# A decoder step on one core: the opening loads the gates' weights and the first slabs among the token tiles

## The chip, the core and the metric

The kernel runs on one core of one Trainium2 chip. The metric is device microseconds (us) of one execution, the median of three runs. TensorE is called PE, VectorE DVE, ScalarE ACT, GpSimd POOL; SyncE (SP) issues every DMA of the part told here. In profile rows PEld is PE's weight load, which overlaps its products.

## The reference, cut to what matters

One step of a two-layer decoder for 1024 prompt rows and 8 x 8 sample rows, 1088 token columns in all, model width 1024. Layer 0 is a gated delta rule; layer 1 attention and both MLPs follow and are not touched by the change. The part told here:

```
xf = rmsnorm(x, ln_mix[0])                  # rows of 1024
proj = xf @ w_in                            # 4 x 1024 columns q,k,v,z, then 16 columns b,a
qkv = silu(causal_conv(proj[..., :3072]))   # 4 taps, state_conv in front of the sample rows
beta = sigmoid(b)
g = -exp(a_log) * softplus(a + dt_bias)
cg = cumsum(g) in each chunk                # enters every head's decay
```

lam of layer 1 is one scalar from four rows of 64 numbers. All products are float32: each operand is split in a high part and the rest, and three products (hi x hi, lo x hi, hi x lo) are summed.

## The kernel before, in words

Activations lie transposed: 1024 features as 8 chunks of 128 partitions, 1092 columns for tokens (1088 and 4 of padding), worked in three groups of 364. Weights come as slabs of 1024 x 128. A slab has five steps, each released by a semaphore: SP loads it into one of two raw buffers (`load_slab`, L176), once the low part of the slab two before has been made; POOL multiplies it by the norm's gain (`scale_slab`, L183); ACT makes its high part (`hi_slab`, L189); DVE the low part (`lo_slab`, L193); PE multiplies (`slab_products`, L203): 8 chunks x 3 products x 3 column groups = 72 matmuls into PSUM banks 0 to 2.

Each engine has its instructions in one hand-written order. The opening, before:

- SP loads a unit matrix, four token tiles (128 rows each), then all small rows and constants, then the other five tiles as buffers come free. One semaphore counts the five constants, among them the unit matrix and the last one sent (`batch_mask`); PE and DVE wait for all five before their first tile.
- Nine token tiles: ACT squares and sums a tile (L344), PE transposes it in eight pieces (L305), ACT copies the high part (L349), DVE makes a diagonal of the sums (L376) and the low part (L382), PE spreads the sums over all partitions with a product of ones and the diagonal (L329). A tile's transposes wait for the low part of the tile two before.
- Then the small rows: gains (`params`, L313 and L353), conv weights (L315), lam (L318), the state of the convolution (24 transposes, L321).
- Only then does SP load the gates' weights (`w_ba`, 128 columns of which the last 16 count, L458) and the first slabs; POOL, ACT and DVE split slab 0 and then the gates' weights.
- The gates: 72 products (L481), times the norm's factor on DVE (L544), nine transposes back to tokens (L488), a chain of small DVE and ACT steps for beta and g, running sums of g by matmuls with triangular and full masks (34 matmuls of 8 columns, L493 and L496, and one of 64, L499), and the exponentials.
- After that the slabs of head 0 in four passes, q, k, v, z (`delta_first_window_*`), called slab 0 to slab 3 here. DVE takes each pass out of PSUM (`evacuate`, L1341), runs the four conv taps and makes the next slab's low part between taps 1 and 2. From slab 1 the first chunk is done group by group (`first_products`, L933), since it waits for the evacuation. Seven more heads and the other layers follow; each is paced by PE.

Of the kernel before, what the change touches and what calls it, by code (L numbers as in the profile page):

```python
# [14 lines left out]
F32 = mybir.dt.float32  # L15
# [102 lines left out]
def program(nc, x_prompt, x_sample, cache_k, cache_v, page_table, state_delta, state_conv,  # L118
# [104 lines left out]
    SROWS = mem.tensor("state_conv_rows", [NB * (TAPS - 1), CONVW])  # L223
# [36 lines left out]
    N_CONST, N_ROWS = 5, 17  # L260
# [3 lines left out]

    def start_sync(sp):
        def const(dst, a, name):
            sp.dma_start(dst, nc.inline_tensor(np.ascontiguousarray(a), name).ap()).then_inc(c_in, 16)

        const(IDENT[:, :], np.eye(P, dtype=np.float32), "c_ident")
        xs = x_sample.rearrange("b q d -> (b q) d")  # L270
        for t in range(U):
            if t == 4:
                const(ONES[:, :], np.ones((P, P), np.float32), "c_ones")
                rows = [(0, ln_mix[0]), (8, ln_mix[1]), (16, ln_mlp[0]), (24, ln_mlp[1]), (32, ln_kv)]
                for r, v in rows:
                    sp.dma_start(PROWS[r:r + KC, :], v.rearrange("(k c) -> k c", c=P)).then_inc(r_in, 16)
                sp.dma_start(PROWS[40:41, :], o_norm_a).then_inc(r_in, 16)
                sp.dma_start(PROWS[41:42, :], subln_b).then_inc(r_in, 16)
                for m in range(2):
                    c = slice(m * B_HD, (m + 1) * B_HD)  # L280
                    sp.dma_start(PROWS[42:43, c], k_norm.rearrange("(a c) -> a c", a=1)).then_inc(r_in, 16)
                    sp.dma_start(PROWS[43:44, c], q_norm_b).then_inc(r_in, 16)
                sp.dma_start(CROWS[:, :], conv_a[0].rearrange("w (r c) -> (w r) c", c=P)).then_inc(r_in, 16)
                sp.dma_start(SROWS[:, :], state_conv[0].rearrange("b w c -> (b w) c")).then_inc(r_in, 16)
                for n, v in enumerate((lam_q1, lam_k1, lam_q2, lam_k2)):
                    sp.dma_start(LROW[:, n // 2, n % 2, :], v).then_inc(r_in, 16)
                const(INC[:, :, :], causal_mask(), "c_inc")
                const(LMASK[:, :, :], level_masks(), "c_levels")
                const(BM[:, :], np.repeat(np.eye(NB, dtype=np.float32), NQ, 0), "c_batch")
            if t >= 4:  # L290
                sp.wait_ge(t_tr.sem, t_tr.at(t - 4))
                sp.wait_ge(t_ss.sem, t_ss.at(t - 4))
            w = tile_width(t)
            src = x_prompt[0, t * P:(t + 1) * P, :] if t < U - 1 else xs
            sp.dma_start(XIN[t % 4][0:w, :], src).then_inc(x_in[t % 4], 16)

    def start_tensor(pe):
        pe.wait_ge(c_in, 16 * N_CONST)
        for t in range(U):
            w = tile_width(t)  # L300
            pe.wait_ge(x_in[t % 4], 16 * (t // 4 + 1))
# [10 lines left out]
        pe.wait_ge(r_in, 16 * N_ROWS)  # L312
        nc.tensor.transpose(PS[:, 3, 0:44], PROWS[:, :], IDENT[0:44, 0:44]).then_inc(s_tr.sem, 1)  # L313
        pe.wait_ge(s_cp.sem, s_cp.at(0))
        nc.tensor.transpose(PS[:, 3, 0:96], CROWS[:, :], IDENT[0:96, 0:96]).then_inc(s_tr.sem, 1)  # L315
        pe.wait_ge(l_dv.sem, l_dv.at(4))
        pe.wait_ge(s_cp.sem, s_cp.at(1))
        nc.tensor.matmul(PS[:, 3, 0:2], ONES[0:1, :], LSC[:, 4:6], start=True, stop=True).then_inc(s_tr.sem, 1)  # L318
        pe.wait_ge(t_lo.sem, t_lo.at(U - 1))
        for r in range(24):  # L320
            mm = nc.tensor.transpose(PS[:, 4 + r // 12, (r % 12) * 24:(r % 12) * 24 + 24],  # L321
                                     SROWS[:, r * P:(r + 1) * P], IDENT[0:24, 0:24])
        mm.then_inc(s_tr.sem, 1)
# [12 lines left out]
    def start_scalar(act):  # L336
        exp_ln_set()
        for t in range(U):
            w = tile_width(t)
            act.wait_ge(x_in[t % 4], 16 * (t // 4 + 1))  # L340
# [7 lines left out]
            for half in range(2):  # L348
# [3 lines left out]
        act.wait_ge(s_tr.sem, s_tr.at(0))  # L352
        nc.scalar.activation(PAR[:, :], PS[:, 3, 0:44], ACT.Copy).then_inc(s_cp.sem, 1)  # L353
        act.wait_ge(s_tr.sem, s_tr.at(1))
        nc.scalar.activation(CW[:, :, :, :].rearrange("p a b c -> p (a b c)"), PS[:, 3, 0:96], ACT.Copy).then_inc(s_cp.sem, 1)
        act.wait_ge(l_dv.sem, l_dv.at(1))
        nc.scalar.activation(LSC[:, 2:4], LSC[:, 0:2], ACT.Exp).then_inc(l_ac.sem, 1)
        act.wait_ge(s_tr.sem, s_tr.at(2))
        nc.scalar.activation(LAM[:, :], PS[:, 3, 0:2], ACT.Copy).then_inc(s_cp.sem, 1)
        act.wait_ge(s_tr.sem, s_tr.at(3))  # L360
        nc.scalar.activation(SCT[:, :, :, :, :].rearrange("p s h b w -> p (s h b w)").rearrange("p (k c) -> p k c", k=2),
                             PS[:, 4:6, 0:288], ACT.Copy).then_inc(s_cp.sem, 1)

    def start_vector(dve):
# [4 lines left out]
        nc.vector.memset(PS[:, 2:4, WIDTH[2]:GRP], 0.0)  # L369
        nc.vector.memset(SSC[:, :], 0.0).then_inc(pads.sem, 1)  # L370
        dve.wait_ge(c_in, 16 * N_CONST)
        for t in range(U):
# [63 lines left out]
    mem = Region(a_lt)  # L436
# [9 lines left out]
    BMF = mem.tensor("batch_mask_full", [P, NB])  # L446

# [6 lines left out]
    def gates_sync(sp):  # L454
        sp.wait_ge(t_dg.sem, t_dg.at(U - 1))
        sp.wait_ge(s_cp.sem, s_cp.at(3))
        end = 4 * D + 2 * H
        sp.dma_start(WBR[:, :, :], w_in_a[0, :, end - P:end].rearrange("(k p) c -> p k c", p=P)).then_inc(gp, 16)  # L458
        sp.dma_start(ADT[:, 0, :], a_log[0, :].partition_broadcast(P)).then_inc(gp, 16)
        sp.dma_start(ADT[:, 1, :], dt_bias[0, :].partition_broadcast(P)).then_inc(gp, 16)  # L460
        bo = np.kron(np.eye(P // NQ), np.ones((NQ, NQ))).astype(np.float32)
        sp.dma_start(BO8[:, :], nc.inline_tensor(bo, "c_batch_ones").ap()).then_inc(gp, 16)
        bm = np.zeros((P, NB), np.float32)
        bm[:NS] = np.repeat(np.eye(NB, dtype=np.float32), NQ, 0)
        sp.dma_start(BMF[:, :], nc.inline_tensor(bm, "c_batch_mask").ap()).then_inc(gp, 16)
# [7 lines left out]
    def gates_tensor(pe):  # L473
# [3 lines left out]
        pe.wait_ge(s_cp.sem, s_cp.at(3))  # L477
# [17 lines left out]
        for u in range(U):
            nc.tensor.matmul(PS[:, 6, u * H:(u + 1) * H], ONES[:, :] if u < U - 1 else BO8[:, :], HSA[:, :, 0, u],  # L496
                             start=True, stop=True)
        pe.wait_ge(g_dve.sem, g_dve.at(11))
        nc.tensor.matmul(PS[:, 7, 0:H * NB], ONES[:, :], GZ[:, :, :].rearrange("p h b -> p (h b)"),  # L499
                         start=True, stop=True).then_inc(g_pe.sem, 1)  # L500

    def gates_scalar(act):
        act.wait_ge(g_pool.sem, g_pool.at(0))
        nc.scalar.activation(WBH[:, :, :], WBR[:, :, :], ACT.Copy).then_inc(g_act.sem, 1)

# [5 lines left out]
        nc.scalar.activation(RSTD[:, 0:T], RSTD[:, 0:T], ACT.Exp, scale=-0.5).then_inc(n_ln.sem, 1)  # L511
        act.wait_ge(g_dve.sem, g_dve.at(4))
# [7 lines left out]
        act.wait_ge(g_dve.sem, g_dve.at(13))  # L520
# [2443 lines left out]
```

## Time and profile before

| | us |
|---|---|
| median of three runs (3389.24 to 3392.11) | 3389.58 |
| the profiled execution | 3391.29 |
| its span in the trace | 3389.4 |
| PE busy in the span | 3260.3 |
| last product of slab 1 (start) | 109.25 |

The profiled execution is 1.7 us above the median; 1.9 us of it lie outside the span. Times in the rows count from the span's start.

### The profile page before, as it was taken

The numbers are of one execution on the slowest core, as the hardware profiler recorded it, in microseconds if no ns is written. First come the engines' busy times: TensorE is split into PE (matmuls) and PEld (weight loads), VectorE is DVE, ScalarE is ACT, GpSimd is POOL, SyncE is SP. The second block draws the span as 40 slices with busy tenths as digits, with TensorE's granted clock in tenths as the row PEclk, the third lists the DMA queues.
The fourth block names the chain that finished last, engine by engine and source line by source line (L and its number), as shares of the span: only waits on it lengthen the run. The fifth ranks groups of instructions, "written<-read, shape, count | busy, mean of one in ns | idle before, by whom it ended". The sixth has DMA issues, their size and how long they took to land. (4 is left out here: it accounts for less than half of the span.)

```text
span 3389.4 us, 56404 instructions
## 1 busy us (share of the span) xinstructions
PE 3260.3 (96%) x23807; PEld 3120.7 (92%) x23807; DVE 1512.1 (45%) x2295; ACT 1130.5 (33%) x2098; POOL 688.1 (20%) x549
## 2 busy tenths in 40 slices
PE   4999999999899999999999999999989999999998
PEld 4999989999799999999998888888879999999998
DVE  2565566665364222222235555555556222223222
ACT  3454455554422111111124444554442211111111
POOL 1212232312213221111113111111113311112210
PEclk7999999999799999999999999999989999999999
DMA  2110111110011111111112222222201111111111
GB/s 91 26 40 27 39 34 34 28 40 27 15 50 38 50 44 44 44 44 44 44 44 72 66 64 63 69 68 61 61 19 38 50 44 44 44 44 49 46 44 66
DMA packets 255556, 157.68 MB, mean 47 GB/s; under 512 B 10016, under 2 KB 252082, under 8 KB 255282
## 3 DMA queue, kind: packets, MB, share of 16 engines
q1 hardware_dynamic: 255306, 154.08, 15.7%
q8 instruction: 190, 3.11, 0.4%
q14 instruction: 60, 0.49, 0.0%
HBM read 133.39 MB, written 18.42 MB: 45 GB/s over the span
## 5 line engine op out<-in xcount | busy, mean ns | idle before, releaser
L203 PE MATMUL ps<-x_hi,w_hi 128*128 128x364 f32 (+1 forms) x2157 | 502.1, 341 | 0.6 <-DVE w_lo L193 0.6
L193 DVE TENSOR_TENSOR w_lo<-w_raw,w_hi 128x1024 fp32r<-128x1024 f32 x200 | 290.8, 1454 | 458.4 <-ACT w_hi L189 458.4
L189 ACT ACTIVATE w_hi<-w_raw 128x1024 fp32r<-128x1024 f32 x200 | 211.6, 1058 | 817.1 <-PE ps L203 597.1
L203 PE MATMUL ps<-x_lo,w_hi 128*128 128x364 f32 (+1 forms) x2157 | 475.5, 329 | 0.0
L203 PE MATMUL ps<-x_hi,w_lo 128*128 128x364 f32 (+1 forms) x2157 | 473.3, 328 | 0.0
L203 PEld LDWEIGHTS ps<-x_hi,w_hi 128*128 128x128 f32 x2157 | 370.0, 189 | 21.7 <-issue 5.3
L203 PEld LDWEIGHTS ps<-x_lo,w_hi 128*128 128x128 f32 x2157 | 373.7, 188 | 0.0
L203 PEld LDWEIGHTS ps<-x_hi,w_lo 128*128 128x128 f32 x2157 | 373.2, 188 | 0.0
L183 POOL TENSOR_TENSOR w_raw<-w_raw,params 128x1024 f32<-128x1024 f32 x120 | 236.2, 1971 | 615.9 <-DMA w_raw<-in_w_in_a 310.8
L1863 DVE TENSOR_TENSOR acc<-ps,acc 128x1092 f32<-128x1092 f32 x128 | 165.6, 1294 | 437.1 <-PE ps L203 437.1
L203 PE MATMUL ps<-hidden_hi,w_hi 128*128 128x364 f32 (+1 forms) x1536 | 339.2, 329 | 0.0
L203 PE MATMUL ps<-hidden_hi,w_lo 128*128 128x364 f32 (+1 forms) x1536 | 338.4, 328 | 0.0
L203 PE MATMUL ps<-hidden_lo,w_hi 128*128 128x364 f32 (+1 forms) x1536 | 338.3, 328 | 0.0
L1883 POOL TENSOR_TENSOR hidden_lo<-tmp,hidden_hi 128x1092 fp32r<-128x1092 f32 x64 | 163.1, 2548 | 793.6 <-ACT hidden_hi L1832 793.6
L203 PEld LDWEIGHTS ps<-hidden_lo,w_hi 128*128 128x128 f32 x1536 | 266.4, 189 | 0.0
L203 PEld LDWEIGHTS ps<-hidden_hi,w_hi 128*128 128x128 f32 x1536 | 266.2, 188 | 0.0
L203 PEld LDWEIGHTS ps<-hidden_hi,w_lo 128*128 128x128 f32 x1536 | 266.1, 188 | 0.0
L1830 ACT ACTIVATE tmp<-tmp 128x1092 f32<-128x1092 f32 x64 | 71.5, 1117 | 411.9 <-DVE tmp L1852 411.9
L1852 DVE SCALAR_TENSOR_TENSOR tmp<-ps,rstd 128x1092 f32<-128x1092 f32 x64 | 82.9, 1296 | 238.1 <-PE ps L203 230.0
L2120 PE MATMUL ps<-x_hi,w_hi 128*128 128x364 f32 (+1 forms) x504 | 175.7, 349 | 0.5 <-DVE mix L2636 0.5
L2120 PE MATMUL ps<-x_hi,w_lo 128*128 128x364 f32 (+1 forms) x504 | 165.2, 328 | 0.0
L2120 PE MATMUL ps<-x_lo,w_hi 128*128 128x364 f32 (+1 forms) x504 | 165.1, 328 | 0.0
(376 smaller groups left out, 5346.0 us busy)
## 6 DMA issues: line engine op xcount, KB each, us to landing
w_raw<-in_w_up SPq DMA_DIRECT2D x64, 512.0 KB, 3.9
w_raw<-in_w_down SPq DMA_DIRECT2D x64, 512.0 KB, 3.3
w_raw<-in_w_in_a SPq DMA_DIRECT2D x32, 512.0 KB, 4.1
w_raw<-in_w_kv SPq DMA_DIRECT2D x16, 512.0 KB, 3.8
cache_pages<-in_cache_k SPq DMA_DIRECT2D x128, 64.0 KB, 1.9
cache_pages<-in_cache_v SPq DMA_DIRECT2D x128, 64.0 KB, 1.9
x_in<-in_x_prompt SPq DMA_DIRECT2D x8, 512.0 KB, 4.0
state_sample<-in_state_delta SPq DMA_DIRECT2D x8, 512.0 KB, 4.1
```

Source lines behind the costliest of these rows:

```text
L183: nc.gpsimd.tensor_tensor(RAW[s.slot][:, :, :], RAW[s.slot][:, :, :], gain(g).unsqueeze(2).to_broadcast([P, KC, P]), ALU.mult).then_inc(w_ ...
L189: nc.scalar.activation(WH[s.slot][:, :, :], RAW[s.slot][:, :, :], ACT.Copy).then_inc(w_hi.sem, 1)
L193: nc.vector.tensor_tensor(WL[s.slot][:, :, :], RAW[s.slot][:, :, :], WH[s.slot][:, :, :].bitcast(F32), ALU.subtract).then_inc(w_lo.sem, 1)
L203: mm = nc.tensor.matmul(PS[:, bank + g, 0:WIDTH[g]], wt, x[:, k, g * GRP:g * GRP + WIDTH[g]], start=(k == 0 and t == 0), stop=(k == chunks ...
L1830: nc.scalar.activation(t, t, ACT.Square).then_inc(self.hid.sem, 1)
L1852: nc.vector.scalar_tensor_tensor(grouped(TMP[up][:, :]), banks(3 * op), 0.0, grouped(RSTD[:, :]), ALU.max, ALU.mult).then_inc(self.free.se ...
L1863: nc.vector.tensor_tensor(grouped(ACC[:, m, :]), banks(3 * ((op + a) % 2)), grouped(ACC[:, m, :]), ALU.add).then_inc(self.free.sem, 1)
L1883: nc.gpsimd.tensor_tensor(HID[par][1][:, s, :], TMP[up][:, :], HID[par][0][:, s, :].bitcast(F32), ALU.subtract).then_inc(self.lo.sem, 1)
L2120: mm = nc.tensor.matmul(PS[:, bank, 0:WIDTH[g]], w[s.slot][:, k, :], x[:, k, g * GRP:g * GRP + WIDTH[g]], start=(k == 0 and t == 0), stop= ...
```

## The change

Sixteen columns of gates, the same arithmetic, another order. The diff, cut to its core:

```diff
+        inline(IDENT[:, :], np.eye(P), "c_ident").then_inc(x_in[0], 16)
+        x_rows_in(sp, 0)
+        x_rows_in(sp, 1)
+        for r, v in ((0, ln_mix), (16, ln_mlp)):
+            sp.dma_start(PROWS[r:r + 16, :], v.rearrange("l (k c) -> (l k) c", c=P)).then_inc(r_in, 16)
...
+        x_rows_in(sp, 2)
+        x_rows_in(sp, 3)
...
+        x_rows_in(sp, 4)
+        load_in(sp, 0, 0)
+        x_rows_in(sp, 5)
...
+        x_rows_in(sp, 8)
+        load_in(sp, 0, 1)
+        inline(INC[:, :, :], causal_mask(), "c_inc").then_inc(c_in, 16)
...
     def start_tensor(pe):
-        pe.wait_ge(c_in, 16 * N_CONST)
...
+            if t == 3:
+                pe.wait_ge(r_in, 16 * N_ROWS)
+                nc.tensor.transpose(PS[:, 3, 0:44], PROWS[:, :], IDENT[0:44, 0:44]).then_inc(s_tr.sem, 1)
...
+            if t == 3:
+                act.wait_ge(s_tr.sem, s_tr.at(0))
+                nc.scalar.activation(PAR[:, :], PS[:, 3, 0:44], ACT.Copy).then_inc(s_cp.sem, 1)
+            elif t == 6:
+                act.wait_ge(g_pool.sem, g_pool.at(0))
+                nc.scalar.activation(WBH[:, :, :], WBR[:, :, :], ACT.Copy).then_inc(g_act.sem, 1)
...
+            if t == 6:
+                gates_split_vector(dve)
...
+        prompt = HSA[:, :, 0, 0:U - 1].rearrange("p h u -> p u h")
+        nc.tensor.matmul(PS[:, 5, 0:(U - 1) * H], INC[:, 0, :], prompt, start=True, stop=True)
+        nc.tensor.matmul(PS[:, 5, last], INC[:, 3, :], sample, start=True, stop=True)
+        nc.tensor.matmul(PS[:, 6, 0:(U - 1) * H], ONES[:, :], prompt, start=True, stop=True)
+        nc.tensor.matmul(PS[:, 6, last], BO8[:, :], sample, start=True, stop=True)
...
             for k in range(KC):
+                if s == 0 and k == 3:
+                    gates_to_token_tensor(pe)
+                if s == 1 and k == 1:
+                    gates_sums_tensor(pe)
...
+        evacuate(dve, 0, 0)
+        gates_sums_vector(dve)
+        for s in range(1, 4):
...
     def delta_all_tensor(pe):
         gates_tensor(pe)
+        start_rows_tensor(pe)
         delta_first_window_tensor(pe)
...
     def delta_all_gpsimd(pool):
+        gates_gpsimd(pool)
         scale_slab(pool, Slab(0), G_MIX0)
```

The unit matrix counts with the first tile's semaphore, and ones are set by DVE instead of loaded. The gains are one of nine DMAs (before 17 with the other rows) that stand behind the second tile; their transpose and copy stand behind tile 3. The gates' weights are sent behind tile 3 and lie in another place of the work area; POOL scales them first, ACT and DVE split them behind tile 6. Conv rows, the state's rows (now 4 x 24 rows of 768, six transposes), `a_log`, `dt_bias` and lam's rows are sent among tiles 5 to 8, the masks after slab 1, and one semaphore counts these 16. `start_rows_*` hold the transposes of conv weights and state and lam's product. Slab 1 is split on ACT and DVE before the gates' chain.

The order on PE around the gates' products (`w_ba`) shows where the small rows went. Before, from the last two sums of squares on:

```order
L329 MATMUL ps<-diag_77,ones 128x128
L329 MATMUL ps<-diag_76,ones 128x64
L313 MATMUL ps<-ident,param_rows 128x44
L315 MATMUL ps<-ident,conv_rows 128x96
L318 MATMUL ps<-lam_scalars,ones 128x2
L321 MATMUL ps<-ident,state_conv_rows 128x24 x24
L481 MATMUL ps<-x_hi,w_ba_hi 128x364 x2
```

Now, the same place:

```order
L326 MATMUL ps<-ident,x_in_65 128x64 x8
L350 MATMUL ps<-diag_77,ones 128x128
L350 MATMUL ps<-diag_76,ones 128x64
L501 MATMUL ps<-x_hi,w_ba_hi 128x364 x2
L501 MATMUL ps<-x_hi,w_ba_hi 128x360
L501 MATMUL ps<-x_lo,w_ba_hi 128x364 x2
```

The products follow the last sum directly. On PE from the end of those products to slab 0 (`w_hi_54`), before:

```order
L481 MATMUL ps<-x_hi,w_ba_lo 128x364 x2
L481 MATMUL ps<-x_hi,w_ba_lo 128x360
L488 MATMUL ps<-ident,ba_features 128x128 x8
L488 MATMUL ps<-ident,ba_features 64x128
L493 MATMUL ps<-head_scalars_all,inc 128x8 x9
L496 MATMUL ps<-head_scalars_all,ones 128x8 x8
L496 MATMUL ps<-head_scalars_all,batch_ones 128x8
L499 MATMUL ps<-g_by_batch,ones 128x64
L203 MATMUL ps<-x_hi,w_hi_54 128x364 x2
```

Now:

```order
L501 MATMUL ps<-x_hi,w_ba_lo 128x364 x2
L501 MATMUL ps<-x_hi,w_ba_lo 128x360
L339 MATMUL ps<-ident,conv_rows 128x96
L342 MATMUL ps<-ident,state_conv_rows 128x96 x6
L344 MATMUL ps<-lam_scalars,ones 128x2
L203 MATMUL ps<-x_hi,w_hi_54 128x364 x2
```

The whole chain of the gates has left this place; the rows stand there. Its running sums on PE are now inside slab 1 (`w_hi_55`):

```order
L967 MATMUL ps<-x_hi,w_lo_57 128x364
L518 MATMUL ps<-head_scalars_all,inc 128x64
L519 MATMUL ps<-head_scalars_all,inc 128x8
L520 MATMUL ps<-head_scalars_all,ones 128x64
L521 MATMUL ps<-head_scalars_all,batch_ones 128x8
L524 MATMUL ps<-g_by_batch,ones 128x64
L203 MATMUL ps<-x_hi,w_hi_55 128x364 x2
```

Four matmuls stand in place of 18, with the product by batches as the fifth; the nine transposes (now L509) stand before chunk 3 of slab 0.

## Rows read from the trace of the kernel before

**Rows 1.** The page, busy time of each engine over the whole span

```profile
PE 3260.3 (96%) x23807; PEld 3120.7 (92%) x23807; DVE 1512.1 (45%) x2295; ACT 1130.5 (33%) x2098; POOL 688.1 (20%) x549
```

**Rows 2.** Stretches: us, PE, PEld, DVE, ACT, POOL busy, PEclk, DMA, GB/s

```profile
4.00:5.00 1.00, 0.00 (x0) 0.00 (x0) 0.00 (x0) 0.00 (x0) 0.00 (x0) 1.00 1.00 406
44.00:46.00 2.00, 0.00 (x0) 0.00 (x0) 0.00 (x0) 0.00 (x0) 0.63 (x1) 0.50 1.05 317
40.00:50.00 10.00, 0.00 (x0) 0.00 (x0) 1.61 (x1) 1.90 (x2) 4.63 (x3) 0.50 0.55 155
```

**Rows 3.** Timeline of PE: start, us, what, count, idle before and releaser

```profile
13.29 3.30 PE L305 MATMUL ps<-ident,x_in 128*128 128x128 f32 x16 [13.29 <-DMA batch_mask<-c_batch]
...
34.40 2.73 PE L321 MATMUL ps<-ident,state_conv_rows 24*128 24x24 f32 x24
53.09 1.28 PE L481 MATMUL ps<-x_hi,w_ba_hi 128*128 128x364 f32 x3 [15.97 <-DVE w_ba_lo L539]
...
66.41 0.65 PE L481 MATMUL ps<-x_hi,w_ba_lo 128*128 128x364 f32 x3
68.61 1.20 PE L488 MATMUL ps<-ident,ba_features 128*128 128x128 f32 x9 [1.56 <-DVE ba_features L544]
74.38 4.01 PE L493 MATMUL ps<-head_scalars_all,inc 128*128 128x8 f32 x18 [4.56 <-DVE head_scalars_all L563]
...
82.50 1.25 PE L203 MATMUL ps<-x_hi,w_hi 128*128 128x364 f32 x3
...
97.75 0.41 PE L933 MATMUL ps<-x_hi,w_hi 128*128 128x364 f32 x1 [0.72 <-DVE conv_in_prompt L1341]
...
109.25 0.66 PE L203 MATMUL ps<-x_hi,w_lo 128*128 128x364 f32 x3
...
140.90 2.19 PE L751 MATMUL ps<-ident,head_scalars 128*128 128x128 f32 x18
```

**Rows 4.** Timeline of ACT in the opening

```profile
5.38 1.06 ACT L344 ACTIVATE sq_token<-x_in 128x1024 f32<-128x1024 f32 x1 [3.36 <-DMA x_in<-in_x_prompt]
...
32.51 0.21 ACT L353 ACTIVATE params<-ps 128x44 f32<-128x44 f32 x1 [0.55 <-PE ps L313]
...
49.16 1.06 ACT L504 ACTIVATE w_ba_hi<-w_ba_raw 128x1024 fp32r<-128x1024 f32 x1 [0.80 <-POOL w_ba_raw L470]
```

**Rows 5.** Timeline of DVE in the opening

```profile
31.99 0.76 DVE L382 TENSOR_TENSOR x_lo<-ps,x_hi 128x256 fp32r<-128x256 f32 x2
...
50.32 2.72 DVE L539 TENSOR_TENSOR w_ba_lo<-w_ba_raw,w_ba_hi 128x1024 fp32r<-128x1024 f32 x1
...
74.36 0.23 DVE L564 TENSOR_TENSOR g_by_batch<-head_scalars_all,batch_mask_full 128x64 f32<-128x64 f32 x1
...
85.28 1.23 DVE L193 TENSOR_TENSOR w_lo<-w_raw,w_hi 128x1024 fp32r<-128x1024 f32 x1
...
109.94 0.98 DVE L1341 TENSOR_TENSOR conv_in_prompt<-ps,rstd 128x364 f32<-128x364 f32 x2 [4.51 <-PE ps L203]
```

**Rows 6.** Timeline of POOL

```profile
49.08 2.88 POOL L183 TENSOR_TENSOR w_raw<-w_raw,params 128x1024 f32<-128x1024 f32 x1
...
185.13 1.90 POOL L183 TENSOR_TENSOR w_raw<-w_raw,params 128x1024 f32<-128x1024 f32 x1 [19.48 <-DMA w_raw<-in_w_in_a]
```

**Rows 7.** Timeline of DVE beside the second of these

```profile
185.25 2.33 DVE L1317 TENSOR_SCALAR q_t<-conv_in_prompt,conv_w_head 128x1024 f32<-128x1024 f32 x1
```

**Rows 8.** Timeline of SP, one small row's DMA

```profile
5.66 0.26 SPq L277 DMA_DIRECT2D param_rows<-in_o_norm_a  x1
```

**Rows 9.** DMA issues: count, KB each, us to landing

```profile
x_in<-in_x_prompt SPq DMA_DIRECT2D x8, 512.0 KB, 4.0
```

**Rows 10.** Stretches: us, PE busy, granted clock (PEclk), DMA, GB/s

```profile
57.00:58.00 1.00, 1.00 (x8) 0.99 0.00 0
76.00:77.00 1.00, 1.00 (x7) 0.50 0.00 0
87.00:88.00 1.00, 1.00 (x6) 0.63 0.29 47
```

More of the change, by code:

```diff
@@ L259, in program @@
     pads = Steps(nc, "pads_set_and_gate_features")
-    N_CONST, N_ROWS = 5, 17
+    N_CONST, N_ROWS = 16, 9
     def tile_width(t):
         return P if t < SEQ // P else NS
-    def start_sync(sp):
[L266 to L295, printed above, removed]
@@ L351, in start_scalar, with start_rows_scalar @@
             ins.then_inc(t_hi.sem, 1)
[L352 to L355, printed above, removed]
+            if t == 3:
[4 more added lines that the diff above has]
+                nc.scalar.activation(WBH[:, :, :], WBR[:, :, :], ACT.Copy).then_inc(g_act.sem, 1)
+    def start_rows_scalar(act):
         act.wait_ge(l_dv.sem, l_dv.at(1))
         nc.scalar.activation(LSC[:, 2:4], LSC[:, 0:2], ACT.Exp).then_inc(l_ac.sem, 1)
[L358 to L362, printed above, removed]
+        hi_slab(act, Slab(1))
+        act.wait_ge(s_tr.sem, s_tr.at(1))
+        nc.scalar.activation(CW[:, :, :, :].rearrange("p a b c -> p (a b c)"), PS[:, 3, 0:96], ACT.Copy)
+        tails = SCT[:, :, :, :, :].rearrange("p s h b w -> p (s h) (b w)").rearrange("p (q c) r -> p c q r", q=4)
+        for c in range(6):
+            rows = PS[:, 3, (c + 1) * 96:(c + 2) * 96] if c < 2 else PS[:, 7, (c - 2) * 96:(c - 1) * 96]
+            ins = nc.scalar.activation(tails[:, c], rows.rearrange("p (q r) -> p q r", q=4), ACT.Copy)
+        ins.then_inc(s_cp.sem, 1)
+        nc.scalar.activation(LAM[:, :], PS[:, 7, 384:386], ACT.Copy).then_inc(s_cp.sem, 1)
     def start_vector(dve):
@@ L394, in start_vector @@
             nc.vector.tensor_scalar(LSC[:, c:c + 1], LSC[:, 6:7], -LAM_INIT, sign, ALU.add, ALU.mult).then_inc(l_dv.sem, 1)
+        lo_slab(dve, Slab(1))
     mem = Region(work_at)
@@ L452, in program @@
     g_dve = Steps(nc, "gate_vector")
[L454 to L465, printed above, removed]
     def gates_gpsimd(pool):
         pool.wait_ge(s_cp.sem, s_cp.at(0))
-        pool.wait_ge(gp, 80)
+        pool.wait_ge(gp, 16)
         nc.gpsimd.tensor_tensor(WBR[:, :, :], WBR[:, :, :],
@@ L565, in gates_vector, with gates_sums_vector, step @@
                                      BMF[:, :].unsqueeze(1).to_broadcast([P, H, NB]), ALU.mult))
+        for i in range(2):
+            nc.vector.memset(RP[i][:, 0:TAPS - 1], 0.0)
+        for i in range(3):
+            nc.vector.memset(QKV[i][:, T:UW], 0.0)
+        step(nc.vector.memset(QD[:, T:UW], 0.0))
+        assert n[0] == 13, n[0]
+    def gates_sums_vector(dve):
+        n = [13]
+        def step(ins):
+            gate_step(dve, n[0], ins)
+            n[0] += 1
         dve.wait_ge(g_pe.sem, g_pe.at(2))
@@ L571, in gates_vector @@
         step(nc.vector.tensor_scalar(HSA[:, :, 0, :], HSA[:, :, 0, :], -1.0, None, ALU.mult))
-        nc.vector.memset(HSA[NS:P, :, 0, U - 1:U], NEG)
-        for i in range(2):
-            nc.vector.memset(RP[i][:, 0:TAPS - 1], 0.0)
-        for i in range(3):
-            nc.vector.memset(QKV[i][:, T:UW], 0.0)
-        step(nc.vector.memset(QD[:, T:UW], 0.0))
-        assert n[0] == 16, n[0]
+        step(nc.vector.memset(HSA[NS:P, :, 0, U - 1:U], NEG))
+        assert n[0] == 17, n[0]
     a_ev = Steps(nc, "conv_in_ready", 4)
@@ L682, in delta_first_sync @@
     def delta_first_sync(sp):
-        for s in range(4):
+        for s in range(2, 4):
             load_in(sp, 0, s)
@@ L1124, in delta_first_window_scalar @@
     def delta_first_window_scalar(act):
-        for s in range(4):
+        for s in range(1, 4):
             hi_slab(act, Slab(s + 1))
@@ L1394, in delta_first_window_vector @@
     def delta_first_window_vector(dve):
+        dve.wait_ge(s_cp.sem, s_cp.at(1))
         conv_weights(dve, 0)
-        for s in range(4):
-            if s > 0:
-                conv_tap(dve, None, 0, s - 1, 0)
-                conv_tap(dve, None, 0, s - 1, 1)
+        evacuate(dve, 0, 0)
+        gates_sums_vector(dve)
+        for s in range(1, 4):
+            conv_tap(dve, None, 0, s - 1, 0)
+            conv_tap(dve, None, 0, s - 1, 1)
             lo_slab(dve, Slab(s + 1))
-            if s > 0:
-                conv_tap(dve, None, 0, s - 1, 2)
-                conv_tap(dve, None, 0, s - 1, 3)
+            conv_tap(dve, None, 0, s - 1, 2)
+            conv_tap(dve, None, 0, s - 1, 3)
             if s == 2:
@@ L1553, in delta_all_vector @@
         lo_slab(dve, Slab(0))
+        start_rows_vector(dve)
         gates_vector(dve)
```

111 lines of the change are left out of this document (70 added, 41 removed).

## The prediction

> **What bounds the kernel now.** I read the page first, then stretches of the span, then the timelines of PE, ACT, SP, DVE and POOL over the first 110 us, last the granted clock. PE is busy for 3260.3 of 3389.4 us [rows 1]: what the other engines do costs time only where PE stands still or runs slowly, and most of that is in the opening. From 40 to 50 us PE does nothing at all, while the transfers run at 155 GB/s on average [rows 2]. PE's timeline gives the milestones [rows 3]: first transposes at 13.29, gates' products from 53.09 to 67.06 (66.41 + 0.65), nine transposes from 68.61, running sums from 74.38, slab 0 from 82.50 to 97.03 (97.75 less the 0.72 of idle), slab 1 from 97.75 to 109.91. From slab 2 on both kernels have the same order, so I compare the end of slab 1 and carry the difference to the end of the program.
>
> The start: ACT squares the first tile at 5.38, when it lands [rows 4], yet PE begins 7.91 us later. Its releaser there is the DMA of the batch mask, the last constant that SP sends [rows 3]. The tiles then take 19.46 us, from 13.29 to DVE's last low part at 32.75 [rows 5]. The 20.3 us up to 53.09 are small rows, the load of weights that starts only then, and the splits. From 67.06 to 82.50, 15.44 us, PE waits for the gates' chain or does its small matmuls.
>
> **The change part by part.**
>
> *The start and the tiles.* The first tile needs its own DMA and the unit matrix only, so PE can begin at 5.38 instead of 13.29. Two ACT instructions come into the loop, whose pace ACT sets: the gains' copy, 0.21, and the high part of the gates' weights, 1.06 [rows 4]. DVE's low part of these weights (1.23 when alone, as for a slab in [rows 5]) and a memset stand behind tile 6, beside ACT's work on tiles 7 and 8; I cost them at nothing because the two further low parts come after ACT's copies anyway; if that cover is gone, 1.4. Products could start at 5.38 + 19.46 + 0.21 + 1.06 = 26.1.
>
> Two things speak for later. The first 16 transposes took 3.30 us [rows 3], 0.21 each, when PE began; a tile and its sums at this pace take more than a tile's 2.16 us (19.46 / 9), so PE may hold the loop back for a tile or two: 0 to 2 us. And POOL now scales three slabs inside the loop. Rows show what that does: DVE's low part of the gates' weights, at 50.32, took 2.72 instead of 1.23, and ended 1.1 after POOL's slab, which itself took 2.88 [rows 5, 6]. At 185.25 a DVE TENSOR_SCALAR with one operand in SBUF took 2.33, since POOL had started a slab 0.12 before for 1.90 [rows 6, 7]. The diagonals of the loop are such TENSOR_SCALARs, and so is each exposed to a wait of up to 1.9 us; the loop leaves DVE some half microsecond a tile to make it up. Three waits less that slack: POOL costs 0 to 4 us. The Trainium skill (SBUF — State Buffer, section Who interferes with whom) says that DVE and GpSimd take a shared port pair by an exclusive lock, whoever issues first, and that a one-source instruction in a two-port mode falls under it; the trace agrees with the 2.33 us, and by this rule every diagonal that meets a slab waits: three whole waits would make the sum 5.7 us worse instead of the 0.9 used next. I take 0.9 for both together, near the lower end, because ACT sets the pace and POOL has three slabs against nine tiles. Start of the products: 27.0, and 53.09 - 27.0 = **26.1 saved**.
>
> *The transfers* that feed this. SP now sends nine small rows before tiles 2 and 3. At some 0.3 us each [rows 8] and 4.0 us to land [rows 9], tile 2, issued near 5.0, lands near 9.0 and is wanted at 5.38 + 2 x 2.16 = 9.7. Before tile 6, 4.6 MB are in the queue (six tiles, two slabs, rows); at 406 GB/s, as between 4 and 5 us, that is 11.3 us, at the 317 of the slabs' loads [rows 2] 14.5, from about 2.5 us on; with its own 1.3 to 1.7 tile 6 is in between 15.1 and 18.7, and is wanted at 18.6. Free as I take it; if every transfer is as slow as a slab and the 2.7 us come on top that a tile needs to land beyond its 1.3 of transfer, it is 2.7 late.
>
> *The gates' products.* 72 matmuls took 13.97 us, beginning at the lower level of the clock: it was granted 0.50, the 1.2 GHz level, between 40 and 50 us [rows 2] and stood at 0.99 in the stretch 57 to 58 [rows 10], after four microseconds of products. At 76 us, among small matmuls, it was back at 0.50 [rows 10]. In the changed kernel PE again has little to do in the last four microseconds before its products, with DVE splitting the weights. I take the same 13.97, a difference of **0**; slab 1's 72 products, all at 2.4 GHz, took 12.16 [rows 3], so a clock that holds saves 1.8 more, and one that rises as late as in slab 0 (87 to 88, five microseconds after its start) costs 0.6.
>
> *Between products and slab 0* 15.44 us go. The whole DVE and ACT chain, from 69.81 to 74.59 [rows 3, 5], now runs beside slab 0, whose last five chunks (7.5 us) follow the transposes; and its second half, with the exponentials, beside slab 1. What comes in is seven transposes and lam's product. The 24 old transposes took 2.73 [rows 3], 0.11 each, so 0.8; lam's two matmuls at 4.01 / 18 = 0.22 each [rows 3]: together 1.3 (the new ones are wider; twice that is the upper end). ACT's seven small copies behind them have slab 0 as cover, 1.4 us if not. **14.1 saved.**
>
> *Slab 0* took 14.53, 2.4 more than slab 1, because the clock was down until 87 to 88 [rows 10]; the preceding 36 small matmuls without a pause had not raised it. Now products at full speed precede it: 12.16, and 1.20 for the nine transposes inside [rows 3]. **1.2 saved.**
>
> *Slab 1* gets the five sums. Each is two matmuls in the trace (18 records for nine instructions [rows 3]), so ten: at 2.19 / 18 = 0.12 us, as the broadcasts at 140.90 ran at 2.4 GHz [rows 3], 1.2; at 0.22, 2.2. I take **1.3 lost**. DVE then takes the sums and waits for five exponentials before the conv taps, by an estimate 3.6 us later than before (first chunk 1.5, sums 1.3, eight small steps of 0.23 each as at 74.36 [rows 5], less the 1.1 in which it still evacuates); it used to sit idle 4.51 us for the end of slab 1 [rows 5], and slab 1 is 1.3 longer: 2.2 remain, so slab 2 does not wait.
>
> The sum: 26.1 + 0 + 14.1 + 1.2 - 1.3 = 40.1 us. The profiled execution took 3391.29, 1.9 outside its span, which does not change: 3351.2. It lay 1.7 above the median of the runs, 3389.58, so the median to expect is **3349.5**.
>
> **The rivals.**
>
> *Late inputs and POOL's port.* Tiles, weights and slabs share one queue, and the loop has no second source of work. If tile 6 is 2.5 us late and the diagonals lose another 2.5, the products start at 32 and the time is 3354.5. For it: the two measured waits behind POOL, and 4.6 MB ahead of a tile. Against: POOL's slabs meet only three of nine tiles, and weights are sent 10 us ahead of their use.
>
> *The gates' chain stays on the path.* PE can't do its sums before DVE has made g. Five chunks, the 0.72 and the first chunk give 9.7 us, the chain took 4.8. Should DVE be held up by more than 4.9, or the taps by more than 2.2, PE waits in slab 1 or before slab 2: a whole chain, 4.8, gives 3354.3. This is also how the change would fail to do what it says.
>
> *The clock stays at 1.2 GHz.* Small matmuls now stand between, in and after the large products. If these breaks keep the granted clock at 0.50, as it stood at 76 us among small matmuls [rows 10], each pass of 12 us takes 12 us more; it decides from the fourth pass on, 4 x 12 = 48 against 40.1: 3397. For it: the clock was low at 40 to 50 and at 76 us, where PE had nothing or only small matmuls. Against: both streams of large products brought it up in four to five microseconds, and the breaks now are 1.2 to 1.3 us long and not idle.
>
> **How the numbers follow.** The forecast's own range is 3345 to 3352.5: clock up at the products (-1.8), no loss in the loop (-0.9) and a slow start gone, against 0.6 of later clock and 0.9 + 1.3 for small matmuls at twice the price; it has 0.70. Late inputs and the port 0.17, the chain 0.06, mixtures that keep less than 33 us 0.04, the clock staying low 0.03. With the first two rivals the range is **3345 to 3357**. A change under 0.2%, 6.8 us, can't be told from none here. Faster by more: 0.95; within: 0.02; slower: 0.03.
>
> **What would show it.** Right: the first transposes near 5.4; gates' products from 26 to 28 us with no wait for DVE beyond tile 8; rows directly behind, no wait before slab 0 (near 42) or before the sums; slab 1 ending at 69 to 71; a DVE gap of about 2 us before the end of slab 1. Wrong: a tile's ACT square released by its DMA; diagonals of 1 us and more beside a slab on POOL; PE idle inside slab 0 or 1; a granted clock of 0.50 beyond 35 us. The prediction would be wrong as a whole if the end of slab 1 came forward by 40 us and the end of the program did not.

## The result, and the profile after

The changed kernel takes 3354.78 us (median of four, 3351.49 to 3367.51), the kernel before in the same round 3390.85: a ratio of 0.9903, interval 0.9885 to 0.9921. That is faster by 36 us. The forecast was 3349.5. The median lies 5.3 above it: outside the forecast's own range of 3345 to 3352.5, and inside the wider one, to 3357, that takes in the first two rivals. With two repeats below there are twelve executions of the changed kernel, from 3350.3 to 3367.5, median 3353.7.

The page, busy time over the span of 3354.6 us (answers to [rows 1]):

```profile
PE 3249.9 (97%) x23761; PEld 3112.1 (93%) x23761; DVE 1511.4 (45%) x2296; ACT 1130.7 (34%) x2103; POOL 686.8 (20%) x549
```

PE's timeline in the opening (answers to [rows 3]):

```profile
4.84 1.54 PE L326 MATMUL ps<-ident,x_in 128*128 128x128 f32 x6 [4.84 <-DMA x_in<-in_x_prompt]
...
16.26 1.09 PE L326 MATMUL ps<-ident,x_in 128*128 128x128 f32 x8 [1.54 <-DMA x_in<-in_x_prompt]
...
20.33 1.93 PE L326 MATMUL ps<-ident,x_in 128*128 128x128 f32 x8 [2.76 <-DMA x_in<-in_x_prompt]
...
27.73 0.79 PE L350 MATMUL ps<-diag,ones 128*128 128x128 f32 x2 [2.20 <-DVE diag L405]
...
29.83 1.25 PE L501 MATMUL ps<-x_hi,w_ba_hi 128*128 128x364 f32 x3
...
43.26 0.66 PE L501 MATMUL ps<-x_hi,w_ba_lo 128*128 128x364 f32 x3
43.76 0.25 PE L339 MATMUL ps<-ident,conv_rows 96*128 96x96 f32 x1
...
44.74 0.76 PE L203 MATMUL ps<-x_hi,w_hi 128*128 128x364 f32 x3
...
58.65 0.40 PE L967 MATMUL ps<-x_hi,w_hi 128*128 128x364 f32 x1 [0.72 <-DVE conv_in_prompt L1379]
...
60.22 0.39 PE L518 MATMUL ps<-head_scalars_all,inc 128*128 128x64 f32 x2
...
61.26 0.74 PE L203 MATMUL ps<-x_hi,w_hi 128*128 128x364 f32 x3
...
71.28 0.66 PE L203 MATMUL ps<-x_hi,w_lo 128*128 128x364 f32 x3
```

PE starts with the first tile. Inside the loop it stands still twice for a tile's DMA and once for a diagonal, and else for about half a microsecond at a time; from 29.83 to the end of slab 1 it has no wait but the 0.72 it had before. The sums take 1.04 (60.22 to 61.26). ACT's squares of the same two tiles, tiles 5 and 6, and its copy of tile 6 (answers to [rows 4]):

```profile
16.23 1.06 ACT L365 ACTIVATE sq_token<-x_in 128x1024 f32<-128x1024 f32 x1 [0.16 <-DMA x_in<-in_x_prompt]
...
20.31 1.06 ACT L365 ACTIVATE sq_token<-x_in 128x1024 f32<-128x1024 f32 x1 [1.84 <-DMA x_in<-in_x_prompt]
...
22.29 1.09 ACT L370 ACTIVATE x_hi<-ps 128x512 fp32r<-128x512 f32 x2 [0.83 <-PE ps L326]
```

Tile 6 was sent late. SP issues its DMAs in order, and seven of small rows stand between tile 5 and tile 6 (SP's timeline, to be read with [rows 8]; the last line is tile 6):

```profile
10.52 0.44 SPq L299 DMA_DIRECT2D conv_rows<-in_conv_a  x1
10.99 1.68 SPq L302 DMA_DIRECT2D state_conv_rows<-in_state_conv  x4
12.71 0.35 SPq L303 DMA_DIRECT2D a_log_dt<-in_a_log  x1
13.11 0.43 SPq L304 DMA_DIRECT2D a_log_dt<-in_dt_bias  x1
13.64 0.37 SPq L271 DMA_DIRECT2D x_in<-in_x_prompt  x1
```

Its buffer, tile 2's, was free from about 11, when ACT and PE had read that tile. Tile 6 landed 6.6 us after it was sent, near 20.2. While it was on its way the queue moved little, and behind it PE's granted clock had fallen (stretches, columns as in [rows 2]):

```profile
17.00:18.00 1.00, 0.57 (x6) 0.38 (x3) 0.96 (x2) 1.00 (x4) 0.90 (x1) 1.00 0.23 69
18.00:19.00 1.00, 0.00 (x0) 0.00 (x0) 0.50 (x1) 0.47 (x1) 0.00 (x0) 1.00 0.92 373
21.00:23.00 2.00, 2.00 (x11) 2.00 (x11) 0.28 (x1) 1.17 (x4) 0.00 (x0) 0.50 1.16 236
```

DVE, two diagonals of the loop and the evacuation behind slab 1 (answers to [rows 5]), and then POOL (answers to [rows 6]):

```profile
21.49 0.28 DVE L405 TENSOR_SCALAR diag<-ident,sum_sq_token 128x128 f32<-128x128 f32 x1 [1.70 <-ACT sq_token L365]
26.14 1.53 DVE L405 TENSOR_SCALAR diag<-ident,sum_sq_token 128x128 f32<-128x128 f32 x1
...
71.97 0.98 DVE L1379 TENSOR_TENSOR conv_in_prompt<-ps,rstd 128x364 f32<-128x364 f32 x2 [2.11 <-PE ps L203]
```

```profile
25.11 2.48 POOL L183 TENSOR_TENSOR w_raw<-w_raw,params 128x1024 f32<-128x1024 f32 x1 [7.21 <-DMA w_raw<-in_w_in_a]
```

A diagonal takes 0.28 alone and 1.53 when it starts 1.03 behind a slab on POOL. The second one is tile 7's; DVE has no pause from there to the products, so this wait is on their path.

Where the 40.1 us went, in the two profiled executions:

| | before | after | ahead by | forecast |
|---|---|---|---|---|
| gates' first product | 53.09 | 29.83 | 23.3 | 26.1 |
| end of slab 1 | 109.91 | 71.94 | 38.0 | 40.1 |
| end of the last product | 3368.88 | 3331.83 | 37.05 | 40.1 |
| end of the span | 3389.4 | 3354.6 | 34.8 | 40.1 |

So 2.1 are missing in the opening, 0.9 go on the way, and 2.2 behind the last product, while the output is written: there the same step waits 1.63 in the kernel before and 3.81 in the changed one (ACT's timeline of each):

```profile
3381.95 0.60 ACT L2914 ACTIVATE y_rows<-ps 128x512 f32<-128x512 f32 x1 [1.63 <-DMA out<-y_rows]
```

```profile
3347.05 0.60 ACT L2953 ACTIVATE y_rows<-ps 128x512 f32<-128x512 f32 x1 [3.81 <-DMA out<-y_rows]
```

Stretches of the changed kernel there (columns as in [rows 2]), and its DMA view from 3343 to 3344 (queue, packets, MB, share; then the issue with its us to landing):

```profile
3343.00:3344.00 1.00, 0.79 (x8) 0.58 (x7) 0.35 (x1) 0.24 (x1) 0.00 (x0) 1.00 1.09 410
...
3346.00:3347.00 1.00, 0.00 (x0) 0.00 (x0) 0.00 (x0) 0.00 (x0) 0.00 (x0) 1.00 0.07 29
```

```profile
q8 instruction: 1, 0.02, 10.9%
issues: line engine op xcount, KB each, median us to landing
out<-y_rows SPq DMA_DIRECT2D x1, 512.0 KB, 4.8
```

A load of instructions stands among this tile's packets, and the tile lands after 4.8 us instead of the 2.6 that is the median of its kind in the kernel before; at the end a share of 0.07, about one of the 16 engines, is still moving.

### The profile page after: what moved, and what is told of

It is laid out like the page before. It is cut to its first block and busy times, and to the rows that moved or that the text cites. A ratio compares the mean times of both kernels' runs of the same rounds, so it can differ in the third digit from the quotient of the medians.

```text
span 3354.6 us, 56314 instructions
## 1 busy us (share of the span) xinstructions
PE 3249.9 (97%) x23761; PEld 3112.1 (93%) x23761; DVE 1511.4 (45%) x2296; ACT 1130.7 (34%) x2103; POOL 686.8 (20%) x549
## 3 DMA queue, kind: packets, MB, share of 16 engines
q8 instruction: 190, 3.11, 0.4%
```

## The experiments

**The opening: e3, e5, e7, e4, e8.**

e3 sends tiles 4 to 6 before slab 0, and the conv's and the state's rows behind slab 1:

```diff
         x_rows_in(sp, 4)
+        x_rows_in(sp, 5)
+        x_rows_in(sp, 6)
         load_in(sp, 0, 0)
-        x_rows_in(sp, 5)
+        x_rows_in(sp, 7)
+        x_rows_in(sp, 8)
+        load_in(sp, 0, 1)
...
-        x_rows_in(sp, 6)
...
-        x_rows_in(sp, 7)
-        x_rows_in(sp, 8)
-        load_in(sp, 0, 1)
```

> Tiles 4, 5 and 6 are sent before slab 0, and the conv rows, the state's rows, a_log, dt_bias and lam's rows only after the last tile and slab 1. In the changed kernel ACT waited 0.16 us for tile 5 and 1.84 for tile 6, and PE's eight transposes of tile 6 then took 1.93 instead of 1.06. Theory C (late inputs make the 2.8 us by which the gates' products start later than 27.0): no tile is waited for by ACT beyond tile 0, and products start at 26.5 to 27.8 instead of 29.8; slab 1 ends 2 to 3 us earlier, at 69 to 70. Rival D (POOL's port is what delays the loop): products start within 1 us of 29.8, with a diagonal of 1.5 us and more behind tile 6. Total 3348 to 3356 by C, with the clock's variation in it.

Tile 6's issue on SP, and the first product on PE:

```profile
11.56 0.33 SPq L271 DMA_DIRECT2D x_in<-in_x_prompt  x1
```

```profile
27.01 0.73 PE L501 MATMUL ps<-x_hi,w_ba_hi 128*128 128x364 f32 x3 [0.32 <-DVE x_lo L411]
```

Products start at 27.01 and slab 1 ends at 68.71. ACT waits for no tile behind the first; PE waits 1.53 for tile 7, of which ACT feels 0.24. In the seven traces that share the changed kernel's opening (the first one, e1, e4, e6, e8, e11, e12) the products start between 28.32 and 30.00, so the lateness of the tiles was most of the missing start. Two causes of it are taken away here at once, and no run parts them. Tile 5, sent at 9.04 behind slab 0, took 7.2 us to land in the changed kernel; sent at 9.55 ahead of the slab it takes 5.1. Tile 6 was sent at 13.64 behind the seven rows and took 6.6; here it is sent 2.1 earlier and takes 5.4. The total is 3356.93 (3353.24 to 3360.64), just above the expected 3348 to 3356, ratio 0.9906 (0.9889 to 0.9922): the 3.2 us of the opening don't show in it.

e5 is e3 with slab 1 behind the masks, so that POOL scales it after the loop:

```diff
-        load_in(sp, 0, 1)
...
         inline(BMF[:, :], bm, "c_batch_mask").then_inc(c_in, 16)
+        load_in(sp, 0, 1)
```

> The changed kernel with tiles 4 to 6 sent before slab 0, as in e3, and slab 1 sent only behind the masks, so that POOL scales it after the loop of tiles. Theory C (late tiles and POOL's port made up the 2.8 us by which the gates' products came late): with one slab less on POOL inside the loop the products start between 26.0 and 27.0 (27.01 in e3), no diagonal of the last three tiles takes more than 0.6, slab 1 ends between 67.5 and 68.8. Rival: the tiles' own pace sets the start, and it stays at 27.0 to 27.4. Theory A (granted clock later in the program falls elsewhere in each execution): the rest behind slab 1 lies anywhere from 3279 to 3283, the median from 3349 to 3356, so the gain of 1 us or less can't be told from e3 and the changed kernel in the total.

The start is at 26.52, as expected, and the last three tiles' diagonals take 0.24 to 0.29. Slab 1 ends at 68.92, a little later than expected: the gates' products took 14.39 here against 13.69 in e3. Behind it 3286.4 us follow, more than the expected 3283; the median is 3353.55. One diagonal earlier in the loop, tile 5's, met a slab, on DVE and beside it on POOL:

```profile
17.86 1.89 DVE L405 TENSOR_SCALAR diag<-ident,sum_sq_token 128x128 f32<-128x128 f32 x1
```

```profile
17.77 1.90 POOL L183 TENSOR_TENSOR w_raw<-w_raw,params 128x1024 f32<-128x1024 f32 x1 [1.18 <-DMA w_raw<-in_w_in_a]
```

It began 0.09 after POOL and ended 0.08 after it. By the Trainium skill (SBUF — State Buffer, section Who interferes with whom) the engine that comes second waits for the whole of the other's instruction; this row agrees. Yet the products came earlier than in e3, so a wait of this length is largely taken up so early in the loop. e10 below has the same opening, without this wait (its diagonal took 0.28):

```profile
26.08 0.74 PE L501 MATMUL ps<-x_hi,w_ba_hi 128*128 128x364 f32 x3 [0.54 <-DVE x_lo L411]
```

So the port's part is some 0.5 (e3 to e5) to 0.9 (e3 to e10), in single traces, and the late tiles' is the rest, 1.3 to 3.0 in the seven traces.

e7 is the kernel before, with the unit matrix on the first tile's semaphore and ones by DVE:

```diff
-        const(IDENT[:, :], np.eye(P, dtype=np.float32), "c_ident")
+        sp.dma_start(IDENT[:, :], ...).then_inc(x_in[0], 16)
...
-                const(ONES[:, :], np.ones((P, P), np.float32), "c_ones")
```

> The kernel before with one edit: the unit matrix counts with the first tile and ones are set by DVE, so that PE need not wait for the five constants. By the prediction's step on the start all of the wait of 7.91 us is saved: first transposes near 5.4, the gates' products 7.5 to 8.0 earlier than before (45.1 to 45.6), slab 1's end between 101.9 and 102.6. Rival (tiles 4 to 8, sent behind the small rows, then come late): 3 to 7 us saved, with ACT's squares of tiles 4 to 6 released by their DMA, slab 1's end between 103 and 107.

```profile
14.89 1.11 PE L303 MATMUL ps<-ident,x_in 128*128 128x128 f32 x8 [1.90 <-DMA x_in<-in_x_prompt]
...
46.44 1.27 PE L481 MATMUL ps<-x_hi,w_ba_hi 128*128 128x364 f32 x3 [16.23 <-DVE w_ba_lo L539]
```

PE starts 8.15 earlier and the products 6.65; tile 4, now wanted earlier, is waited for. Slab 1 ends at 102.76, 7.15 earlier, between the two theories. The other 16.6 of the 23.3 us by which the changed kernel's products come forward are the rows moved behind them and the loads moved ahead; that is read from the timelines, and no run undoes it alone.

e4 puts the gates' transposes and sums before slab 0 again:

```diff
         start_rows_tensor(pe)
+        gates_to_token_tensor(pe)
+        gates_sums_tensor(pe)
         delta_first_window_tensor(pe)
```

> Only the place of the gates' chain is undone: the nine transposes and the five sums stand before slab 0 again, everything else as in the changed kernel. Theory: PE now waits for DVE's factor (1.3 us from the end of the products, 0.8 of it beside the rows), and for the chain of 4.8 us from the transposes to g, and the clock may fall in that gap; slab 0 starts 8 to 9 us later than in the changed kernel (44.7 us to 53), its products cost 0 to 2.5 more for the clock, and inside slabs 0 and 1 2.1 us less stand: slab 1 ends 6 to 9 us later, at 78 to 81. Rival: the chain was already hidden beside other work and slab 1 ends within 2 us of 71.9.

```profile
44.68 1.20 PE L509 MATMUL ps<-ident,ba_features 128*128 128x128 f32 x9 [0.57 <-DVE ba_features L570]
50.44 0.69 PE L518 MATMUL ps<-head_scalars_all,inc 128*128 128x64 f32 x2 [4.56 <-DVE head_scalars_all L589]
```

Slab 1 ends at 79.41, 7.5 later, as expected: hiding the chain is worth what its 4.56 of wait and the small matmuls at 1.2 GHz cost. The median, 3365.12, is 11.4 above that of the twelve; in the trace 3282.2 us lie behind slab 1, no more than the changed kernel itself takes there (3279.5 to 3285.5), so only the 7.5 can be put down to the chain.

e8 undoes the edit on the sums alone, 18 instructions for four:

```diff
-        nc.tensor.matmul(PS[:, 5, 0:(U - 1) * H], INC[:, 0, :], prompt, start=True, stop=True)
...
+        for u in range(U):
+            nc.tensor.matmul(PS[:, 5, u * H:(u + 1) * H], INC[:, 0 if u < U - 1 else 3, :], HSA[:, :, 0, u],
```

> The changed kernel with the running sums as 18 instructions of 8 columns in place of 4, at the same place inside slab 1; the diff's edit on the sums alone undone. By the prediction's price, 0.12 us a matmul in two passes each: 28 more matmuls, 3.4 us, so that the sums take 4.0 to 4.8 instead of 1.04 and slab 1 ends 3 to 4 us later than in the changed kernel (75 to 76). Rival (in a stream at 2.4 GHz a matmul of 8 columns is limited by its weight load, about half of it hidden): 1 to 2 us, slab 1's end 73 to 74. Rival 2 (the breaks of small matmuls lower the granted clock for slab 1): 5 us and more.

```profile
59.87 2.07 PE L516 MATMUL ps<-head_scalars_all,inc 128*128 128x8 f32 x18
...
64.20 1.25 PE L203 MATMUL ps<-x_hi,w_hi 128*128 128x364 f32 x3
65.26 1.11 PE L203 MATMUL ps<-x_lo,w_hi 128*128 128x364 f32 x3
```

The sums, in the trace 36 matmuls of 8 columns (18, 16 and 2, not the 34 named ahead) and two of 64, take 4.33 instead of 1.04, 0.11 each and near the price. Behind them three products take 1.11 instead of 0.66, until 67.1: the granted clock is 0.50 from 64 to 67, as in the second rival, for 1.4 us more. Slab 1 ends at 76.30, 4.4 later and a little above the expectation. One execution took 3353.64: nothing of it is seen in the total.

**What varies behind the opening: e1, e2, e6, e9, e10.** e1 and e2 repeat the two kernels unchanged:

> The changed kernel once more, nothing edited. In its first trace slab 1 ends at 71.9 us, 38.0 earlier than before, but the program ends only 34.8 earlier: 3.2 us were given back behind slab 1. Theory A: they went to stretches in which the granted clock stood at 0.50, which fall elsewhere in each execution; then slab 1 ends again at 70 to 74 us, the time from there to the end of the span differs from the first trace's 3282.7 by 1 to 10 us, and the difference is about half the difference in microseconds spent at 0.50. Theory B: the change itself makes a later place slower by 3 us; then the time behind slab 1 is again 3282 to 3284 and the same stretch is longer than before. Median of five rounds: A 3350 to 3358.

> The kernel before once more, for a second trace of it. Theory A: slab 1 ends at 109 to 112 us as before, and the time from there to the end of the span differs from the first trace's 3279.5 by more than 1 us, by about half of the difference in time at a granted clock of 0.50. Theory B: the time behind slab 1 is 3279 to 3280 again, since nothing in this kernel was changed.

e1: 3353.03, span less slab 1's end 3279.5 against 3282.7 in the first trace, as theory A has it. e2: 3389.37, and 3279.1 against 3279.5: here theory A missed, and theory B's 3279 to 3280 came true. For its length, what varies most is the last head's scan, where PE has only small matmuls (times from its first product to the first one of the next layer's slabs, with the mean granted clock, from a row of stretches each):

| | scan, us | clock |
|---|---|---|
| before, e2, e7 | 48.8, 47.9, 47.9 | 0.53, 0.58, 0.57 |
| changed: first, e1, e12 | 44.4, 46.9, 48.7 | 0.65, 0.60, 0.54 |
| e3, e5, e8 | 46.6, 48.8, 46.8 | 0.58, 0.54, 0.62 |
| e4, e11 | 42.5, 40.6 | 0.74, 0.74 |
| e6, e9, e10 (filled) | 40.1, 40.0, 40.0 | 0.98, 0.98, 0.97 |

The stretch behind the scan, up to the last product, takes 2420.9 (e11) to 2436.2 us (e9). Added up from the granted clock, the fourteen traces have 54.0 to 90.3 us at 0.50 there, and on a straight line through them each of these goes with 0.43 us more; no trace lies more than 1.9 us off it.

e6 fills it:

```diff
+                elif not (s == 1 and k < 2):
+                    ...
+                    for f in range(4):
+                        nc.tensor.matmul(PS[:, f % 3, 0:364], XH[:, 0, 0:P], XH[:, 1, 0:364], start=True, stop=True)
```

> The changed kernel, opening as it is, with four products of 128x364 in each of 22 places of the last head's scan, where PE otherwise does only small matmuls; their results are not used. Theory A (the 34 to 51 us at a granted clock of 0.50 in this scan cost time, and their varying length makes part of what the total varies by): the stretch at 0.50 there shrinks to under 10 us, a scan step goes from 3.84 to about 2.6 us, the program is 6 to 14 us shorter than the changed kernel: a median of 3339 to 3348, and the rest behind slab 1 is 3266 to 3275. Rival A2 (the scan is paced by the hand-over between PE, ACT and DVE, the clock costs nothing there): no shorter; with 88 products of 0.15 us in front of the scan's own, 0 to 8 us longer, 3352 to 3362.

One step of the scan (two of its first rows) in the third trace of the changed kernel, and in e6:

```profile
867.50 0.77 PE L902 MATMUL ps<-v_scaled,inverse_t 128*128 128x128 f32 x2 [0.53 <-DVE state L1333]
...
871.33 0.77 PE L902 MATMUL ps<-v_scaled,inverse_t 128*128 128x128 f32 x2 [0.53 <-DVE state L1333]
```

```profile
868.36 0.46 PE L902 MATMUL ps<-v_scaled,inverse_t 128*128 128x128 f32 x2
...
870.97 0.46 PE L902 MATMUL ps<-v_scaled,inverse_t 128*128 128x128 f32 x2
```

3.83 against 2.61 a step: the clock sets the scan's pace, and the large products beside the small ones cost less than it gives back. The median is 3348.18 (3343.45 to 3349.65, the trace being of the fastest), ratio 0.9880 (0.9863 to 0.9896), just above theory A's.

e9 puts the same fill into the kernel before:

> The kernel before with the 88 products of e6 in the last head's scan; their results are not used. Theory A (the scan's time goes with its time at a granted clock of 0.50, whatever the opening does): the scan goes from 48.8 and 47.9 to about 40 us, the median from 3390.4 to 3382 to 3386. Then e6 less this kernel is the change's worth with the scan's part of the variation out: 36 to 40 us, by the prediction 40.1. Rival (the opening moves what the later stretches cost, and before's scan loses nothing): 3388 to 3392, and a difference of 42 us or more.

The scan took 40.0, but the median is 3386.79, between theory A's and the rival's, and the ratio 0.9994 (0.9985 to 1.0002): no gain that can be told. The trace is of the slowest of its twelve executions, 8.9 above their median. In it 2436.2 us lie between scan and last product, 90.3 of them at 0.50, against 2426.6 and 2428.0 with 70.5 and 72.3 in the two traces of before. So a stretch at 1.2 GHz that is taken away at one place can come back in the attention part, where PE pauses often; what decides that, no run here shows. The medians of e9 and e6, from two rounds, lie 38.6 apart, within theory A's 36 to 40.

e10 is e5 with the fill:

> e5 and e6 in one kernel: tiles 4 to 6 before slab 0, slab 1 behind the masks, and 88 products in the last head's scan, whose results are not used. Both theories: slab 1 ends at 68.5 to 69.5. Theory A: the scan takes about 40 us and the rest behind slab 1 is 3268 to 3276; with the 2 to 3 us of the opening below e6's 3348.2 the median is 3342 to 3348. Rival (the opening's 2 to 3 us are lost in what varies later, as in e3 and e5): no different from e6, 3347 to 3350.

Slab 1 ends at 67.80, earlier than expected, and 3277.8 us follow it, more than theory A's 3276. The median is 3343.29 (3337.78 to 3347.33), ratio 0.9860 (0.9842 to 0.9879): the lowest median measured, as theory A has it, though its interval meets e6's.

**The end: e11, e12.** e11 adds waits to the changed kernel, e12 is the changed kernel again:

```diff
     def start_tensor(pe):
+        for i in range(60):
+            pe.wait_ge(pads.sem, pads.at(0))
...
+        if g is None:
+            for i in range(60):
+                pe.wait_ge(d_wc.sem, d_wc.at(h))
```

> The changed kernel with 120 more waits on PE, all for semaphores long reached: 60 before the first tile, where PE stands idle, 60 behind the last head's scan, where it stands idle for 5.67 us. They change nothing but the place of later instructions in PE's stream. Theory D (the 2.2 us at the very end came from a load of PE's instructions that falls among the output's transfers; it stands at a fixed count of instructions, 256 from the one before, which is 20 us of products): 120 instructions more move it 8 to 10 us ahead, out of the last 21 us of the program, and the time from the last product to the end goes from 22.0 and 22.8 back to 20.5 to 20.7; before slab 1's end nothing changes by more than 0.5 us. Rival (the output's transfers vary by themselves): 22 us or more again as likely as not, wherever the load falls.

> The changed kernel a third time, unchanged. Theory D: the load falls again 11 to 17 us before the end, among the output's transfers, and the time from the last product to the end is 21.9 to 22.9. Rival: it varies by itself, and can be 20.6 with the load in the same place. Theory A: the rest behind slab 1 less this last part varies by up to 4 us again (3260.9 to 3259.9 less 2.3 in the first two), the median lies between 3350 and 3356.

(The two figures at the end of e12's text should read 3259.9 and 3257.5; the third is 3263.0.) Where the load stands, in e11 from 3313.9 to 3315, before the last product ends at 3316.42, and in e12 from 3339 to 3340, 6 us behind its last product:

```profile
q8 instruction: 1, 0.02, 6.7%
```

```profile
q8 instruction: 1, 0.02, 5.9%
```

From the last product to the end e11 took 20.57, e12 22.54, as theory D said. Slab 1 ended at 69.85 in e11, 0.4 before e12's and 2.1 before the first trace's, so the expected half microsecond didn't hold against that one. In all fourteen traces: six have such a load among the output's transfers and take 21.95 to 22.81; eight have none there and take 20.55 to 20.61. Before's two are among the eight, the changed kernel's three among the six. The queue made 190 loads of 3.11 MB in the program, 16.4 KB each, one per 250 of PE's matmuls and weight loads; the Trainium skill (Runtime: NRT & Kernel Launch, section Instruction fetch mechanics) says blocks of 16 KiB or 256 instructions, fetched over a DMA queue at a cost that is mostly hidden. The size agrees; in the six traces the cost isn't hidden, since it falls on the output. Medians of 3354.34 (e11, 3338.76 to 3363.57) and 3355.77 (e12, 3350.71 to 3361.39) can't tell 2 us apart.

## Why the prediction was right, and where it was not

*Right.* PE starts with the first tile (4.84, forecast 5.4). The gates' products took 14.1 with the same rise of the clock in them (13.97), the rows 0.82 (1.3), slab 0 13.2 (13.36), the sums 1.04 (1.3); DVE still stood 2.11 before slab 1's end (2.2), so the chain is hidden, and e4 shows what it costs in the open. The clock held: no rival that makes the change slower came near.

*The step that failed* is the start of the products at 27.0: they began at 29.83, 28.62 and 29.39 in three traces. In it, tile 6 was taken as free. Its landing, 15.1 to 18.7, was worked out from the bytes in the queue and not from when SP could send it: SP reached it at 13.64, behind seven rows that took it 3 us, although the same price, some 0.3 us a row, had been set for the nine rows ahead of tile 2. It landed near 20.2, within the bound of 2.7. In the first trace ACT, which sets the loop's pace, waited 0.16 and 1.84 for tiles 5 and 6, and 0.83 for PE, whose transposes of tile 6 took 1.93 instead of 1.09 with the granted clock at 0.50 (21 to 23 us) after it had stood still; these make the 2.8. In e1 tile 5, behind slab 0, was the late one (0.90), in e12 tile 6 (0.66). e3 gives the time back by the order of the transfers alone. The 0.9 set down for PE's pace and POOL's port was right in size: without late tiles e3 starts at 27.01, and with no diagonal held up either, e10 at 26.08, where the prediction had 26.1 without any loss. The rival of late inputs thus was the case in mechanism, about half in size: 2.8 of its 5.0; that its 3354.5 is so near the result is partly chance. Two of the prediction's own signs of being wrong were there, a square released by its DMA and a diagonal of over 1 us beside a slab.

*The other 3.2* is the sentence that carries slab 1's difference to the end. From slab 2 on the order is the same, but not the time. The 0.9 are what is left of 2.0 us more up to the last head's scan, 4.5 less in it and 3.4 more behind it. The changed kernel's three traces take 3279.5, 3282.7 and 3285.5 behind slab 1, so a difference of this size comes without any change. That the clock makes it is shown for the scan and, over all traces, for the stretch behind it; for these 0.9 it isn't, since the changed kernel's first trace had 122.9 us at 0.50 between slab 1 and the last product and the kernel before 129.7. The 2.2 at the end are a load of PE's instructions among the output's transfers. e11 shows that the number of instructions ahead of the load decides where it falls, and what it costs; that the change's fewer instructions on PE put it there is argued from that. The four first executions also lay about 1 above the median of all twelve.

## What to carry to other kernels

Work out a transfer's place in its queue as carefully as an engine's: count not only the bytes ahead of it but also when the engine that issues it gets to it. Here seven rows of a few KB to 72 KB held a tile of 512 KB back by 2.1 us on SP, and a slab in front held another back in the queue. Carry a gain to the end of a program only as far as the trace of the same kernel repeats itself, and measure that with a second trace before reading differences of 3 us. A stretch of small matmuls has a price at either clock. Large products in its pauses can shorten it, as in e6, but the gain can be lost elsewhere, as in e9; its length is the first place to look for variation.

## What was not expected of the hardware

A satisfied wait is an instruction too: 120 of them moved a load of PE's instructions by 8 us against the last product, and took 2 us off what follows it. The queue all but stopped for a microsecond with a tile under way: 69 GB/s between 17 and 18 us, 373 in the next; of 248 packets from 16.4 to 17.8 us, 226 were under 512 B, so the small rows may be the reason, but no run parts them from the rest. A load of 16 KB among a tile of 512 KB held that tile back by 2.2 us, more than its own bytes explain; why is open. And a granted clock of 0.50 over small matmuls made one unchanged scan take anything from 40.6 to 48.8 us.
